# Output projections of eight prompt chunks moved into the sample's attention, and a later place for the gate weights' loads

### Which function is being tuned?

```python
h = _rmsnorm(x, ln_w)
proj = jnp.einsum("bsd,de->bse", h, w_in)
q, k, v, g_a, u_f, g_f = jnp.split(proj, SPLITS, axis=-1)
q = _apply_rope(_rmsnorm(q.reshape(B, S, N_Q_HEADS, HEAD_DIM), q_norm), cos, sin)
k = _apply_rope(_rmsnorm(k.reshape(B, S, N_KV_HEADS, HEAD_DIM), k_norm), cos, sin)
y_attn = _block_attention(q, k, v) * jax.nn.silu(g_a)       # 8 query heads, 2 key heads, 64 wide
y_four = _fourier_mix(u_f, w_f, b_f) * jax.nn.silu(g_f)     # 4 groups of 128
y = jnp.concatenate([y_attn, y_four], axis=-1)              # 1024 wide
x = x + jnp.einsum("bse,ed->bsd", y, w_out)                 # the output projection
return _rmsnorm(x, final_norm)
```

### Which lines change?

The output projections of prompt chunks 8 to 15 (DEFERRED) no longer run during the next chunk. Their mixed rows (512 KB a chunk) are stored to a DRAM buffer ("ds"), loaded again during the sample's attention ("dl") into the space of the prompt's keys, and projected there, in pieces of eight matmuls, with as many pieces in each sample chunk as bring it to 123 background slots. The gate weights (loads 12 to 19) are loaded and scaled beside rows 22 to 29, where they stood beside rows 10 to 26; bias and last norm's weights are loaded after more loads have been issued. Attention steps are listed unit by unit, so that background work stands behind each unit and not behind each group; the Fourier matmuls are cut into halves ("fx", "fo"). Ten groups of attention, where there were nine, come ahead of the first chunk's background work. A finished accumulator is multiplied by its gates and then by its reciprocals in two VectorE operations, where four did both at once. The buffers of the Fourier input (mtb, y1b) are single.

```diff
-        "fx": 432, "fo": 436, "yt": 220, "out": 216}
+        "fx": 216, "fo": 218, "yt": 220, "out": 216}
+DEFERRED = [8, 9, 10, 11, 12, 13, 14, 15]
...
 def window(C):
+    outs = prev and C - 1 not in DEFERRED
...
+    add(prev and not outs, ("ds", C - 1))
-    add(prev, *parts("out", B, 0))
+    add(outs, *parts("out", B, 0))
...
+ROOM = 123
+def deferred():
+    todo = []
+    for n, C in enumerate(DEFERRED):
+        B = 2 * C
+        todo += [parts("out", B, 0), parts("out", B, 1) + [("os", B)],
+                 parts("out", B + 1, 0) + [("of", B)], parts("out", B + 1, 1) + [("os", B + 1), ("of", B + 1)]]
+        if n + 2 < len(DEFERRED):
+            todo[-1] += [("dl", DEFERRED[n + 2])]
+    if todo:
+        todo[0] = [("dl", C) for C in DEFERRED[:2]] + todo[0]
+    given = {}
+    for C in range(NC_P, NCH):
+        room = ROOM - sum(cost(x) > 0 for x in window(C))
+        given[C] = []
+        while todo and (room >= 8 or C == NCH - 1):
+            given[C] += todo.pop(0)
+            room -= 8
+    return given
...
-EARLY = {32: [0, 1, 2, 3], 33: [4, 5, 6, 7, 8]}
+EARLY = {32: [0, 1, 2, 3], 33: [4, 5, 6, 7, 8, 9]}
...
 BESIDE_PROMPT = {
-    2: [("wc", 8)], 4: [("wc", 9)], 5: [("qc", 0)], 6: [("wc", 10)], 7: [("qc", 1)], 8: [("wc", 11)], 10: [("wc", 12)],
-    12: [("hl", 0), ("wc", 13)], 14: [("rq", 0), ("rq", 1), ("wc", 14)], 16: [("wc", 15)],
-    17: parts("q", 0), 18: [("qq", 0)], 19: [("qn", 0)], 20: parts("q", 1) + [("wc", 16)], 21: [("qq", 1)],
-    22: parts("ga", 0) + [("wc", 17)], 23: [("tg", "ga", 0), ("qn", 1)], 24: [("eg", "ga", 0), ("qt", 0), ("wc", 18)],
-    25: parts("ga", 1), 26: [("tg", "ga", 1), ("wc", 19)], 27: [("eg", "ga", 1)], 28: [("qt", 1)],
+    2: [("wc", 8)], 4: [("wc", 9)], 5: [("qc", 0)], 6: [("wc", 10)], 7: [("qc", 1)], 8: [("wc", 11)],
+    12: [("hl", 0)], 14: [("rq", 0), ("rq", 1)],
+    17: parts("q", 0), 18: [("qq", 0)], 19: [("qn", 0)], 20: parts("q", 1), 21: [("qq", 1)],
+    22: [("wc", 12)], 23: [("qn", 1), ("wc", 13)], 24: [("qt", 0), ("wc", 14)], 25: [("wc", 15)],
+    26: parts("ga", 0) + [("wc", 16)], 27: [("tg", "ga", 0), ("wc", 17), ("qt", 1)], 28: [("eg", "ga", 0), ("wc", 18)],
+    29: parts("ga", 1) + [("wc", 19)], 30: [("tg", "ga", 1)], 31: [("eg", "ga", 1)],
 }
...
+    def cycle(self, i, burst, at):
+        pair_ = [g for g in (i, i + 1) if g < NG]
...
+        for g in pair_:
+            if not burst:
+                self.upto(g + 2, g + 1)
...
+            for u in GROUPS[g]:
...
+                self.unit(u)
+                held += at.pop(UNIT_NO[u], [])
+                self.plan += held
+                held = []
...
-        m = inside_long(beside_long(merge(window(C), sides[C])) if C < NC_P else window(C))
+        m = inside_long(beside_long(merge(window(C), sides[C])) if C < NC_P else merge(window(C), given[C]))
...
+            if C >= NC_P:
+                now = UNIT_NO[GROUPS[g0 + 3 + int(k * (g1 - g0 - 7) / slots)][-1]]
+                k += cost(x) > 0
...
+            elif k == "ds":
+                C = x[1]
+                e.wait_ge(S["yTa"], 2 * C + 2)
+                e.wait_ge(S["fo"], 4 * C + 4)
+                e.dma_start(out=ydf[DN[C]][:, 0:1024], in_=yTa.rearrange("p a b -> p (a b)")).then_inc(S["ds"], 16)
+                e.dma_start(out=ydf[DN[C]][:, 1024:2048], in_=yTf[C % 2].rearrange("p a b -> p (a b)")).then_inc(S["ds"], 16)
+            elif k == "dl":
+                C = x[1]
+                j = DN[C]
+                e.wait_ge(S["ds"], 32 * (j + 1))
+                if j < 2:
+                    e.wait_ge(S["qk"], GROUP_OF[NC_P - 1, 3, NP - 1] + 1)
+                else:
+                    e.wait_ge(S["om"], OUTN[2 * DEFERRED[j - 2] + 1, 1] + 1)
+                e.dma_start(out=dy[j % 2].rearrange("p a b -> p (a b)"), in_=ydf[j]).then_inc(S["dl", j % 2], 16)
```

More of the change, by code:

```diff
@@ L276, in beside_long @@
         need = [n for n, y in enumerate(held) if NEEDED_BY.get(y[0]) == x[0]
-                and (y[1:] == x[1:] if y[0] != "h" else y[1] == x[1]) or y[0] == "eg" and x[0] == "fo" and y[2:] == x[1:]]
+                and (y[1:] == x[1:] if y[0] != "h" else y[1] == x[1]) or y[0] == "eg" and x[0] == "fo" and y[2:] == x[1:3]]
         if need:
@@ L297, in inside_long @@
         if x[0] in SHORT:
-            if x[0] == "tr" and x[-1]:
+            if x[0] in PARTS and x[-1]:
                 held[-1].append(x)
@@ L319 @@
 AFTER = {
[L320 to L324, removed]
+    "tg": lambda x: [(x[1:], 9)],
+    "eg": lambda x: [(("tg",) + x[1:], 5)],
+    "qn": lambda x: [(("qq", x[1]), 7)],
+    "kn": lambda x: [(("kq", x[1]), 7)],
+    "of": lambda x: [(("os", x[1]), 5)],
 }
 BESIDE_PROMPT = {
-    2: [("wc", 8)], 4: [("wc", 9)], 5: [("qc", 0)], 6: [("wc", 10)], 7: [("qc", 1)], 8: [("wc", 11)], 10: [("wc", 12)],
@@ new lines, with __init__, upto, unit @@
+    12: [("hl", 0)], 14: [("rq", 0), ("rq", 1)],
[3 more added lines that the diff above has]
+    29: parts("ga", 1) + [("wc", 19)], 30: [("tg", "ga", 1)], 31: [("eg", "ga", 1)],
+}
+class Attention:
+    def __init__(self, plan):
+        self.plan, self.s, self.e, self.late = plan, 0, 0, []
+    def upto(self, s, e):
+        while self.s <= min(s, NG - 1) or self.e <= min(e, NG - 1):
+            if self.s <= min(s, NG - 1):
+                self.plan.append(("S", self.s))
+                self.s += 1
+            else:
+                self.plan.append(("E", self.e))
+                self.e += 1
+    def unit(self, u):
+        C, hp, kt = u
+        self.plan.append(("V", UNIT_NO[u]))
+        if self.late:
+            self.plan.append(self.late.pop())
+        if kt == nkt(C) - 1:
+            self.plan.append(("F", C, hp))
+            self.late = [("G", C, hp)]
+    def single(self, i):
+        self.upto(i + 2, i + 1)
+        for u in GROUPS[i]:
+            self.unit(u)
+    def cycle(self, i, burst, at):
+        pair_ = [g for g in (i, i + 1) if g < NG]
+        held = []
+        starts = [u for g in pair_ for u in GROUPS[g] if u[2] == 0]
+        for g in pair_:
+            if not burst:
+                self.upto(g + 2, g + 1)
+            elif g == i:
+                self.upto(i + 3, i + 1)
+                self.upto(i + 3, i + 2)
+            else:
+                self.upto(i + 3, i + 3)
+            for u in GROUPS[g]:
+                if N_ACC == 1 and starts and u == starts[-1]:
+                    rest = [n for gg in pair_ for v in GROUPS[gg] for n in [UNIT_NO[v]] if n >= UNIT_NO[u]]
+                    self.plan += held + [x for n in rest for x in at.pop(n, [])]
+                    held = []
+                self.unit(u)
+                held += at.pop(UNIT_NO[u], [])
+                self.plan += held
+                held = []
+        assert not held
@@ L346, in make_plan @@
     side_first, side_its, side_last = pass1(NP, NT)
-    plan += last[:2] + side_first[:8] + [("A", i) for i in EARLY[NP]] + last[2:3] + side_first[8:]
-    plan += [("A", i) for i in EARLY[NP + 1]] + last[3:]
+    att = Attention(plan)
+    plan += last[:2] + side_first[:8]
+    for i in EARLY[NP]:
+        att.single(i)
+    plan += last[2:3] + side_first[8:]
+    for i in EARLY[NP + 1]:
+        att.single(i)
+    plan += last[3:]
     side = [x for it in side_its for x in it] + side_last
@@ L359, in make_plan @@
         c += cost(x)
-    bg = []
+    at, given = {}, deferred()
     for C in range(NCH):
-        m = inside_long(beside_long(merge(window(C), sides[C])) if C < NC_P else window(C))
-        lo, hi = GROUP_OF[C, 0, 0], GROUP_OF[C, 3, nkt(C) - 1]
+        m = inside_long(beside_long(merge(window(C), sides[C])) if C < NC_P else merge(window(C), given[C]))
+        lo, hi = UNIT_NO[C, 0, 0], UNIT_NO[C, 3, nkt(C) - 1]
         tot = float(sum(cost(x) for x in m))
         if C == 0:
-            lo = max(0, N_EARLY - 3)
-        c, span = 0.0, hi - lo - 6
-        at, done = {}, {}
+            lo = UNIT_NO[GROUPS[N_EARLY][0]] - 6
+        c, span = 0.0, hi - lo - 12
+        done = {}
+        slots, k = sum(cost(x) > 0 for x in m), 0
+        g0, g1 = GROUP_OF[C, 0, 0], GROUP_OF[C, 3, nkt(C) - 1]
         for x in m:
-            now = lo + 3 + int(c / tot * span)
+            now = lo + 6 + int(c / tot * span)
+            if C >= NC_P:
+                now = UNIT_NO[GROUPS[g0 + 3 + int(k * (g1 - g0 - 7) / slots)][-1]]
+                k += cost(x) > 0
             if x[0] in AFTER:
@@ L375, in make_plan @@
             c += cost(x)
[L376 to L382, removed]
+    for i in range(N_EARLY, NG, 2):
+        att.cycle(i, False, at)
+    assert not at
+    plan += att.late + tail(NCH - 1)
     return plan
@@ L425, in place_loads, with nth @@
     return out, slot, before
+def nth(k, early):
+    return {x[1]: n for n, x in enumerate([y for y in early if y[0] == k])}
+WC_EARLY = [x for x in make_plan() if x[0] == "wc" or x == ("h", NP - 1)].index(("h", NP - 1))
 NX, NX_EARLY = 4, 8
+NPT = 3
 PLAN, XSLOT, XBEFORE = place_loads(make_plan(), NX, NX_EARLY)
```

(145 more changed lines are left out.)

128 lines of the change are left out of this document (67 added, 61 removed).

### Where does the old version spend its time?

How to read it: one execution, slowest core, us unless ns; L and a number is a source line. 1 busy time by engine, 2 the same in 40 slices (tenths; PEclk the granted TensorE clock), 3 DMA queues, 4 the chain that set the end, 5 groups by cost and what they waited for, 6 DMA issues and landing times.

```text
span 2404.0 us, 82746 instructions; the slowest of 8 cores (2395.9 to 2404.0 us)
## 1 busy us (share of the span) xinstructions
PE 2176.8 (91%) x29864; PEld 1192.0 (50%) x30224; DVE 1156.9 (48%) x2866; ACT 2108.8 (88%) x2337; POOL 650.5 (27%) x1065
## 2 busy tenths in 40 slices
PE   5878799999999999999999999998989998989886
PEld 3544445555455554555455545555555555555543
DVE  3774576666766667666775543232323232323213
ACT  3647688888888888888888999999999999999996
POOL 3781343233432344233442322020202020202000
PEclk9998899999999999999999999999999999999999
DMA  8944222222112222222212210101010101010100
GB/s 258 316 153 127 93 84 65 101 85 76 68 58 85 86 76 68 67 85 86 76 59 75 77 49 20 38 20 38 20 38 20 38 16 42 16 42 15 42 2 37
DMA packets 81573, 169.44 MB, mean 70 GB/s; under 512 B 15776, under 2 KB 36000, under 8 KB 81184
## 3 DMA queue, kind: packets, MB, share of 16 engines
q1 hardware_dynamic: 81184, 164.12, 20.9%
HBM read 120.04 MB, written 44.04 MB: 68 GB/s over the span
## 4 chain that ended last, share of the span: by engine, by line
PE 53%; ACT 25%; issue 9%; DVE 6%; POOL 4%; DMA 1%; SPq 1%; ACTq 0%; DVEq 0%; POOLq 0%; another core or an unknown queue 0%
ACT arena L862 24%; PE psum L673 17%; PE psum L699 17%; PE psum L847 4%; PE psum L810 3%; PE psum L744 2%; PE psum L785 2%; PE psum L799 2%; PE psum L820 1%; DMA ysp<-arena 1%; ACT arena L897 1%; PE psum L719 1%; DVE arena L1093 1%; DVE arena L917 1%; PE psum L829 1%
## 5 line engine op out<-in xcount | busy, mean ns | idle before, releaser
L862 ACT ACTIVATE arena<-psum 128x1024 bf16<-128x1024 f32 x2048 | 1985.4, 1056 | 179.1 <-PE psum L673 128.7
L673 PE MATMUL psum<-arena 64*128 64x256 bf16 x8192 | 814.1, 275 | 128.9 <-ACT arena L862 113.3
L699 PE MATMUL psum<-arena 128*128 128x65 bf16 x16384 | 879.2, 196 | 1.7 <-ACT arena L862 0.7
L699 PEld LDWEIGHTS psum<-arena 128*128 128x128 bf16 x16384 | 628.3, 98 | 441.4 <-issue 441.0
L673 PEld LDWEIGHTS psum<-arena 64*128 64x128 bf16 x8192 | 256.7, 94 | 578.9 <-issue 555.9
L847 PE MATMUL psum<-arena 128*128 128x512 bf16 x618 | 198.7, 380 | 10.8 <-DVE arena L1093 6.5
L1180 POOL TENSOR_SCALAR arena<-arena 128x1 f32<-128x1 f32 x96 | 21.0, 219 | 545.7 <-DVE arena L965 506.8
L1073 DVE COPY arena<-psum 128x512 f32<-128x512 f32 x96 | 66.0, 688 | 152.7 <-PE psum L810 104.6
L1202 POOL TENSOR_SCALAR arena<-arena 128x8 f32<-128x8 f32 x48 | 9.7, 202 | 470.7 <-DVE arena L1048 468.4
L810 PE MATMUL psum<-arena 128*128 128x256 bf16 x768 | 127.2, 272 | 0.1
L1150 POOL TENSOR_TENSOR arena<-arena 128x128 f32<-128x128 f32 (+1 forms) x96 | 70.4, 733 | 207.9 <-DVE arena L1055 139.6
(11 more groups left out here) (88 smaller groups left out, 2346.9 us busy)
## 6 DMA issues: line engine op xcount, KB each, us to landing
arena<-xs SPq DMA_DIRECT2D x80, 512.0 KB, 3.6
arena<-xp SPq DMA_DIRECT2D x64, 512.0 KB, 4.4
yp<-arena SPq DMA_DIRECT2D x32, 512.0 KB, 2.7
hts<-arena SPq DMA_DIRECT2D x48, 256.0 KB, 5.1
arena<-hts SPq DMA_DIRECT2D x24, 512.0 KB, 3.7
arena<-w_in SPq DMA_DIRECT2D x32, 256.0 KB, 7.6
yo<-arena SPq DMA_DIRECT2D x16, 512.0 KB, 2.6
arena<-mt SPq DMA_DIRECT2D x24, 256.0 KB, 4.4
```

The costliest lines, as they stand in the source:

```text
L673: ins = e.matmul(bank(b)[:, o:o + 256], kT[jb][64 * ab:64 * ab + 64, kt * 128:(kt + 1) * 128], qT[C % 2][64 * ab:64 * ab + 64, hp, :], sta ...
L699: ins = e.matmul(acc(H, t, ab), pT[i % 3][:, o:o + 128], vx[jb][:, kt, ab, :], start=(kt == 0 and t == 0 and ab == 0), stop=(kt == nkt(C) ...
L862: e.activation(pT[i % 3][:, 0:512 * len(g)], bank(S_BASE[i % 2], len(g)), AF.Exp, scale=0.125).then_inc(S["ex"], 1)
```

### How long did it take before?

| what | value |
|---|---|
| time, median of 3 runs | 2406.11 us (2404.84 to 2492.5) |
| profiled execution: span of its slowest core | 2404.0 us |
| spans of its 8 cores | 2395.9 to 2404.0 us |
| TensorE (PE) busy | 2176.8 us, 91% |
| ScalarE (ACT) busy | 2108.8 us, 88% |
| VectorE (DVE) busy | 1156.9 us, 48% |
| GpSimd (POOL) busy | 650.5 us, 27% |
| exp, L862, x2048 | 1985.4 us busy |
| output projection, L847, x618 recorded | 198.7 us busy, 10.8 us idle before it |

### Faster or slower?

About level: a run takes 0.27% less time than it did.

| what | before | changed |
|---|---|---|
| undisturbed runs | 2404.8 to 2408.7 us | 2399.2 to 2400.7 us |
| ratio | 1 | 0.9973, 95% interval 0.9962 to 0.9985 |
| profiled execution, slowest core | 2404.0 us | 2398.3 us |

The plain median of the changed kernel's nine executions, 2487.75 us, is no measure of it, as five of them fell in the chip's slower state, which the ratio leaves out. The gain is 0.27%, some 6 us, where 45 us were forecast.

A forecast was written before the change was run, and what follows sets the result against it. TensorE was taken to bound the prompt's attention and ScalarE's exp the sample's, so TensorE work moves from the first to the second. 2406 - 48 + 10 - 5 - 2 = 2361 us, range 2338 to 2385 us.

The forecast's parts named there:

- The price of the moved matmuls: Prompt's attention: 0.216 us a matmul, 6.9 us for a chunk's 32, 48 us for seven projections.
- the slack that would take them: Sample's chunks: 5.2 us of added pieces on 11.6 us slack; 1 to 1.5 us lost per chunk, 10 in all.
- so nearly all of it counts: Prompt chunks: TensorE-bound and still above the exp's 60 to 62 us, so nearly all 48 us are gained.
- The two small terms: Front: 4 MB of gate weights behind the prompt's rows, 5 us gained; finer placement of background work, perhaps 2 us.
- the forecast 68.7: Prompt's attention: a chunk falls from 75.6 to about 68.7 us without its projection.
- The strongest counter-case: Sample's stage: both engines near full fall into lockstep, giving back 48 us and more, about 2415 us.

The follow-up runs named there:

- the first edit alone: Changed kernel with two buffers for the normed rows, loaded a chunk early; 2378.3 us, ratio 0.9904.
- the second alone: Changed kernel with the second query tile's statistics ahead of the first tile's scaling in chunks without a projection, rows loaded late; 2389.2 us, ratio 0.9943.

### Why the prediction failed

The prediction was 2361 us with a range from 2338 to 2385; the changed kernel takes 2400. Point by point:

- **The price of the moved matmuls: nearly right, and the slack that would take them: there.** A chunk's 32 matmuls were priced at 6.9 us; TensorE's busy time in chunk 12 was 73.3 us with nothing deferred and 66.8 us with the deferral and both long stops taken out, 6.5 us less (medians over the cores). The sample's exp-bound chunks were said to take three more bursts of eight each at 1 to 1.5 us, 10 us in all. Chunks 17 to 23 took 836.8 us with the moved work and 836.1 us in the same kernel with nothing deferred, and the end behind the last exp 2.3 us more, so it cost about 3 us. That they took 842.0 us before is due to the rest of the change. In 300 us TensorE went from 271.2 to 280.8 us of work and ScalarE still had 317 exps for 319.
- **The failed step: "so nearly all of it counts".** The prediction took 7 x 6.9 = 48 us off the prompt's chunks because TensorE was the busy engine there and the exp's floor lay lower. The seven chunks gave back 9.1 us by the medians of the cores (531.2 to 522.1 us; on the slowest core 4.2 us), some 1.3 us a chunk instead of 6.9, and the first sample chunk lost 10.7 us, so 1.6 us were lost where 48 were to be won. The main cause is that the projections did a second job: they stood in TensorE's in-order queue between a background result being started and being used. With them gone, the query matmuls came almost directly behind the gates, and their rows, which can be loaded only after the gates have read the single buffer, landed 5.2 us after the load was issued: TensorE stood still 6.8 us in chunk 15 and 4.9 us in chunk 16, all attention behind it. And VectorE, waiting 5.4 us for a power that GpSimd computed only after a rope, held back the eviction of a bank: 5.0 and 3.5 us more.
- **The sign was in the trace before.** Chunk 0 had no projection either, and there TensorE waited 5.3 us for such a load of rows (4.5 to 5.8 us on the eight cores). Part of that lateness is of another kind: the load was issued 4.8 us after the last gate matmul, behind a store that waited for VectorE.
- **What shows it.** With two buffers for the rows and their load a chunk earlier, TensorE's work unchanged, the time was 2378 us; with the second tile's statistics also taken before the first tile's scaling it was 2361 us, 39 us less than the changed kernel, at a ratio of 0.981 (0.979 to 0.982) to the kernel before. In chunks 9 to 16 the first edit alone gave 15.5 us, the second alone 16.3 us and both 31.1 us. With nothing deferred the time was 2392 us (ratio 0.9935), so the deferral in the form tried lost 8 us. The early load without any deferral left chunks 9 to 16 as they were (648.8 for 648.6 us), so the stops there are the deferral's own; it gave 6 us at the start, by taking away chunk 0's stop. Set against that kernel, the deferral without its long stops wins 25 us (median span of the cores 2356.1 for 2381.2 us), where 38 us were forecast for it (48 less 10).
- **What else the load waited for stays open.** The deferral's stores stand ahead of the load: it was issued 0.8 us after the last gate matmul and took 5.2 us, with nothing deferred 0.2 and 3.8 us. Some 2 us of the 6.8 us may be theirs; no run parts them.
- **Stops cost more than their length.** In chunk 15 the four groups around the 6.8 us stop took 13.4 us instead of about 4.2, 9.2 us more: the granted clock was 0.53 from 1345 to 1356 us, the lower of its two levels (1.2 GHz for 2.4 GHz) for most of it. The Trainium skill, page "TensorE: Matmul & The Clock Gate", section "HAM oscillation — how this bites in real kernels", tells of a kernel in which waits for a DMA drop the clock again and again; this trace agrees, with 0.53 around the stop and 1.00 ahead of it.
- **In-order queues.** The trace shows VectorE's eviction, whose matmuls were done, run only after the scaling ahead of it had waited 5.4 us. The Trainium skill's page "PSUM — Partial Sum Buffer", section "Engine vs sequencer instructions", states that the queues of ScalarE, VectorE and GpSimd are strictly first in, first out and that matmuls start in program order; the trace agrees.
- **The two small terms: mis-sized.** 5 us were given to the gate weights' later loads and 2 to the finer placement. The start and chunk 0 took 2.4 us less by the medians of the cores (7.1 us less on core 2, whose start was the longest of the eight), and DMA was still busy 94% of the first 120 us. The kernel with nothing deferred, which has all the rest of the change, gained 15 us (0.65%). By the medians of the cores' stretches these are 1.4 us at the start, 1.8 in chunks 1 to 8, 2.9 in chunks 9 to 16, 6.0 in chunks 17 to 23 and 1.1 behind the last exp. Which part of the change brought it was not tried apart.
- **2361 us of the kernel with both edits is the forecast's number by luck, not by its sum.** There chunks 9 to 15 gave 29.4 us (531.2 to 501.8), not 48, a chunk taking 71.8 us (chunk 12) against the forecast 68.7, and the start gave 9.0 us, most of it by an edit that the forecast did not have. What remains of the 48 lies, as far as the trace tells, in smaller stops of the same kind: in three chunks TensorE waited 3.8 us for a rope and 5.6 us for evictions before background matmuls, 3.1 us a chunk; with nothing deferred it was 0.7 us a chunk. This was not tried.
- **The strongest counter-case named the wrong stage.** It had the sample's stage fall into lockstep. The loss came from the stage that was relieved and from the first chunk behind it.

### What carries over to other kernels?

Work taken out of an in-order queue takes its spacing with it. Before counting its time as a gain, list what stood on either side of it: what does the next instruction wait for, when can that start, and how long does it take (here a load of 5.2 us that a single buffer held until the last gate matmul, and a rope of 5 us ahead of a power)? A place in the old trace where that work is already absent is worth a look: here chunk 0, with its stop of 5.3 us. If after such a change both engines are below full (269 and 263 of 300 us), look for stops of the queue in the timeline by chunk, not at the shares of the page.

### What did the runs show of the hardware?

- Behind each stop of some microseconds the clock stood at its lower level for several more: the granted clock was 0.50 for 5.8 us behind the 6.8 us stop, for 5.1 us behind the 5.0 us stop and for 5.9 us behind the 3.5 us stop. The 6.8 us stop cost 9.2 us in all.
- Both engines can be nearly full at once: in the sample of the kernel with both edits (rows early, statistics first) ScalarE was busy 299.8 and TensorE 291.4 of 300 us (core 6), and seven chunks took 836.9 us, less than the 842.0 us before with 24 matmuls fewer a chunk. The stretch of that kernel:

```profile
1500.00:1800.00 300.00, 291.35 (x4232) 152.31 (x4232) 87.95 (x186) 299.79 (x332) 32.87 (x50) 1.00 0.13 43
```
